# Eight key products in the opening instead of five, value banks emptied ahead of the log decay, and the residual scaled before the last root

**Profiler page.** The page is one execution under the profiler, slowest core; times in us unless marked ns, Lnnn a source line. Parts: engine busy times, 40 slices in busy tenths (PEclk is TensorE's granted clock), DMA queues, the critical chain, the costliest instruction groups (busy, mean ns, idle before and its releaser), DMA issues.

```text
span 519.5 us, 8476 instructions; the slowest of 8 cores (497.5 to 519.5 us)
## 1 busy us (share of the span) xinstructions
PE 484.3 (93%) x3232; PEld 441.8 (85%) x3232; DVE 395.9 (76%) x678; ACT 244.0 (47%) x468; POOL 121.5 (23%) x83
## 2 busy tenths in 40 slices
PE   1578899999999999999999999999999999999994
PEld 1357777778897888889899998999999999999993
DVE  2668646768684898679975887898787878788854
ACT  5245635655153544553567365443434343434343
POOL 2000011002110111011100002466464646463500
PEclk9979888888888888999999999999999999999998
DMA  7999999777765534354127893366555565652002
GB/s 201 318 331 335 298 319 334 246 223 245 249 194 172 163 122 163 122 161 144 42 62 225 263 287 118 115 193 218 177 190 170 196 180 185 187 179 82 2 0 82
DMA packets 27994, 97.32 MB, mean 187 GB/s; under 512 B 3361, under 2 KB 4658, under 8 KB 27698
## 3 DMA queue, kind: packets, MB, share of 16 engines
q1 hardware_dynamic: 27954, 96.78, 58.8%
HBM read 95.72 MB, written 1.05 MB: 186 GB/s over the span
## 4 chain that ended last, share of the span: by engine, by line
PE 86%; DVE 4%; DMA 4%; ACT 3%; issue 1%; SPq 1%; POOL 0%; DVEq 0%; ACTq 0%; POOLq 0%
PE ps L482 19%; PE ps L450 19%; PE ps L452 18%; PE ps L451 18%; DMA raw<-in_ada 4%; PE ps L714 2%; DVE arena L1193 1%; PE ps L733 1%; PE ps L518 1%; PE ps L517 1%; PE ps L624 1%; PE ps L789 1%; SPq L369 1%; PE ps L612 1%; DVE w_lo L1181 1%
## 5 line engine op out<-in xcount | busy, mean ns | idle before, releaser
L1181 DVE TENSOR_TENSOR w_lo<-raw,w_hi 128x1024 fp32r<-128x1024 f32 x82 | 142.0, 1757 | 8.6 <-ACT w_hi L850 8.6
L450 PE MATMUL ps<-h_hi,w_hi 128*128 128x258 f32 x416 | 118.7, 285 | 1.2 <-POOL h_lo L425 0.8
L452 PE MATMUL ps<-h_hi,w_lo 128*128 128x258 f32 x416 | 118.0, 284 | 0.0
L451 PE MATMUL ps<-h_lo,w_hi 128*128 128x258 f32 x416 | 117.7, 283 | 0.0
L482 PE MATMUL ps<-hx,raw 128*128 128x258 f32 (+1 forms) x336 | 94.9, 444 | 2.1 <-ACT arena L934 1.4
L482 PEld LDWEIGHTS ps<-hx,raw 128*128 128x128 f32 x336 | 71.9, 217 | 20.7 <-issue 4.9
L850 ACT ACTIVATE w_hi<-raw 128x1024 fp32r<-128x1024 f32 x82 | 83.3, 1045 | 11.4 <-PE ps L452 8.8
L450 PE MATMUL ps<-km_hi,w_hi 128*128 128x256 f32 x288 | 86.5, 300 | 0.8 <-DVE km_lo L1476 0.8
L451 PE MATMUL ps<-km_lo,w_hi 128*128 128x256 f32 x288 | 82.2, 285 | 0.0
L452 PE MATMUL ps<-km_hi,w_lo 128*128 128x256 f32 x288 | 82.1, 285 | 0.0
L450 PEld LDWEIGHTS ps<-h_hi,w_hi 128*128 128x128 f32 x416 | 79.0, 190 | 2.0 <-issue 1.1
(11 more groups left out here) (186 smaller groups left out, 670.4 us busy)
## 6 DMA issues: line engine op xcount, KB each, us to landing
raw<-in_ada SPq DMA_DIRECT2D x48, 512.0 KB, 9.4
raw<-in_wup SPq DMA_DIRECT2D x44, 512.0 KB, 5.4
raw<-in_win SPq DMA_DIRECT2D x24, 512.0 KB, 6.2
raw<-in_wdown SPq DMA_DIRECT2D x22, 512.0 KB, 4.6
raw<-in_xt SPq DMA_DIRECT2D x14, 512.0 KB, 5.0
raw<-in_xp SPq DMA_DIRECT2D x14, 512.0 KB, 6.7
raw<-in_wout SPq DMA_DIRECT2D x8, 512.0 KB, 4.4
resid<-in_xw SPq DMA_DIRECT2D x1, 1152.0 KB, 18.4
```

What stands on the lines that cost most here:

```text
L450: mm(dst, wh, xh, start=start, stop=False)
L451: mm(dst, wh, xl, start=False, stop=False)
L452: return mm(dst, wl, xh, start=False, stop=stop)
L1181: V.tensor_tensor(w_lo[SLOT[s]][:, 0:n], raw_of(SLABS[s])[:, 0:n], w_hi[SLOT[s]][:, 0:n].bitcast(F32), ALU.subtract).then_inc(sem["lo_dve" ...
```

**Old kernel.**

| what | value |
|---|---|
| time, median of 3 runs | 518.22 us (517.21 to 518.5) |
| the profiled execution's own time | 521.71 us |
| its span, slowest core (1) | 519.5 us, granted clock 0.932 |
| cores 0 to 3, median | 518.7 us, granted clock 0.932 |
| cores 4 to 7, median | 499.2 us, granted clock 0.989 |
| busy on the slowest core: PE, DVE, ACT, POOL | 93%, 76%, 47%, 23% |
| chain that ended last, by engine | PE 86%, DVE 4%, DMA 4%, ACT 3% |
| bytes moved | 97.32 MB, mean 187 GB/s |

**Task.**

```python
c_act = silu(c); mod = c_act @ ada_w + ada_b           # six rows of 1024: shift, scale, gate, twice
h = modulate(rms_norm(x, norm1_g), sh1, sc1)
proj = h @ w_in
q, k, v, g_out, a_lr, u = split(proj)
log_a = log_sigmoid(a_lr @ w_alpha + b_alpha) / 16
o = gla_chunked(q, k, v, log_a)                        # S_t = diag(exp(log_a_t)) S_{t-1} + k_t^T v_t, o_t = q_t S_t
o = rms_norm(o, gla_norm_g) * silu(g_out)
u = u_val * sigmoid(u_gate)
u = causal_depthwise_conv(u, conf_dw_w) + conf_dw_b    # width 31
u = silu(group_norm_tokenwise(u)) @ conf_pw_w + conf_pw_b
x = x + gt1 * (concat([o, u]) @ w_out)
h = modulate(rms_norm(x, norm2_g), sh2, sc2)
z_gate, z_val = split(causal_depthwise_conv(h @ w_up, ffn_dw_w) + ffn_dw_b)   # width 3
x = x + gt2 * ((silu(z_gate) * z_val) @ w_down)
return rms_norm(x, final_g)
```

**Modification.** EARLY goes from 5 to 8: the key products of blocks 5, 6 and 7 move from the loop into the opening. Their slabs are streamed between the shift rows (OPENING), and ScalarE and VectorE take their work in that same order. The early slabs take six split buffers in turn, not two. Products 5 to 7 reuse PSUM banks 0 to 2, which ScalarE has copied out by then, and three more buffers hold them; for that a clearing on GpSimd moves into the loop. Slab `x` 0 comes behind the first own projection's. In the loop ScalarE copies value projections and turned values out ahead of the three functions of the log decay, and VectorE leaves three taps of steps 8 and 9 until behind the log decay. At the end VectorE multiplies the residual with the gain before the root is there, then multiplies two rows at a time with the root; the stores wait for pairs.

```diff
-EARLY = 5
+EARLY = 8
 SLABS = [("xt", i) for i in range(EARLY)] + [("x", i) for i in range(EARLY)]
...
 ADA_FIRST = (5, 4, 2, 2, 2, 1, 1, 0, 0, 0, 0, 0, 0, 0)
-STREAM = [("ada", 8), ("ada", 9), ("xt", 0)] + [("ada", m) for m in range(10, 16)] + [("xt", 1), ("ada", 0), ("ada", 1)]
-STREAM += [("xt", 2), ("ada", 2), ("ada", 3), ("xt", 3)] + [("ada", m) for m in range(4, 8)] + [("x", 0)]
+STREAM = [("ada", 8), ("ada", 9), ("xt", 0)] + [("ada", m) for m in range(10, 16)] + [("xt", 1), ("xt", 2)]
+OPENING = [("ada", 0), ("ada", 1), ("xt", 3), ("ada", 2), ("xt", 4), ("ada", 3), ("ada", 4), ("xt", 5), ("ada", 5), ("xt", 6), ("ada", 6), ("ada", 7)]
+STREAM += OPENING
 _ada = list(range(16, 44))
...
     if _n == 0:
-        STREAM.append(("xt", EARLY - 1))
+        STREAM += [("x", 0), ("xt", EARLY - 1)]
     if _n + 1 < NPRE:
...
 AFTER_X = (0, 1, 4, 5, 2, 3)
-SLOT = [{"xt": _i % 2, "x": 2 + _i % 4}.get(_k, AFTER_X[(_s - NPS) % NS]) for _s, (_k, _i) in enumerate(SLABS)]
+SLOT = [{"xt": _i % (NS if _i < EARLY else 2), "x": 2 + _i % 4}.get(_k, AFTER_X[(_s - NPS) % NS]) for _s, (_k, _i) in enumerate(SLABS)]
 BEFORE = [max((_t for _t in range(_s) if SLOT[_t] == SLOT[_s]), default=None) for _s in range(len(SLABS))]
...
     "y_added sq2 sq2_sum ms2_done ln2 rstd2 h2 edge h2_hi h2_lo scale2_ready "
-    "conv_in conv_mid conv_done silu_done s_prod s_hi s_lo down_done d_added sq3 ms3_done ln3 rstd3 out_ready stored"
+    "conv_in conv_mid conv_done silu_done s_prod s_hi s_lo down_done d_added sq3 ms3_done ln3 rstd3 out_ready x3 stored"
 ).split()
...
         kk += [arena[:, 8 * W + 4 * OUTW + i * (NKA + 1):][:, 0:NKA + 1] for i in range(3)]
+        kk += [arena[:, opening + turns + 2 * OUTW + i * (NKA + 1):][:, 0:NKA + 1] for i in range(EARLY - 5)]
         ends = area(8 * W + 4 * OUTW + 3 * (NKA + 1), KD, EDGE)
...
                     load(resid.rearrange("p k t -> p (k t)"), a["xw"], "xw_in")
-                if name == ("xt", 3):
+                if name == ("ada", 4):
                     load(alpha[:, :], a["alpha"], "alpha_in")
...
             for m in range(KD):
-                sp.wait_ge(sem["out_ready"], m + 1)
+                sp.wait_ge(sem["out_ready"], m // 2 + 1)
                 sp.dma_start(a["out"][m], hx[:, m, HALO:W]).then_inc(sem["stored"], 16)
...
-            nc.gpsimd.memset(arena[:, at_local + 2 * OUTW:][:, 0:4 * OUTW], 0.0).then_inc(sem["zero_set"], 1)
-            pool.wait_ge(sem["zero_set"], 1)
             nc.gpsimd.memset(la_sum[:, :], 0.0).then_inc(sem["la_sum"], 1)
...
                 nc.gpsimd.memset(q_st[rest, head, :], 0.0).then_inc(sem["zero_set"], 1)
-                pool.wait_ge(sem["zero_set"], head + 2)
+                pool.wait_ge(sem["zero_set"], head + 1)
             for n in range(NPRE):
...
                 nc.gpsimd.tensor_tensor(acck[:, :], acck[:, :], kn[n % 2][:, :], ALU.add).then_inc(sem["acck"], 1)
+                if n == EARLY:
+                    nc.gpsimd.memset(arena[:, at_local + 2 * OUTW:][:, 0:4 * OUTW], 0.0).then_inc(sem["zero_set"], 1)
...
                 wh, wl = split_slab(SLAB["xt", n])
-                return three(ps[min(n, 4)][:, 0:NKA], wh[:, k, :], wl[:, k, :], wk_hi[:, k, :], wk_lo[:, k, :], k == 0, k == KD - 1)
+                return three(ps[n % 5 if n < EARLY else 4][:, 0:NKA], wh[:, k, :], wl[:, k, :], wk_hi[:, k, :], wk_lo[:, k, :], k == 0, k == KD - 1)
...
                 pe.wait_ge(*lo_done(SLAB["xt", n]))
+                if 5 <= n < EARLY:
+                    pe.wait_ge(sem["kraw"], n - 4)
                 for k in range(KD):
...
                     pe.wait_ge(sem["kk_done"], n + 1)
-                    nc.tensor.transpose(ps[4][0:LOWRANK + 1, NKA:NKA + P], kk[n % EARLY][:, 256:NKA + 1], ident).then_inc(sem["t_done"], 1)
+                    nc.tensor.transpose(ps[4][0:LOWRANK + 1, NKA:NKA + P], kk[n if n < EARLY else n % 5][:, 256:NKA + 1], ident).then_inc(sem["t_done"], 1)
                 if n >= 2:
...
                 act.wait_ge(sem["a_done"], n + 1)
-                A(kk[n][:, 0:NKA], ps[n][:, 0:NKA], ACT.Copy).then_inc(sem["kraw"], 1)
+                A(kk[n][:, 0:NKA], ps[n % 5][:, 0:NKA], ACT.Copy).then_inc(sem["kraw"], 1)
...
                 A(wk_hi[:, k, :], wk[:, k, :], ACT.Copy, scale=scale1[:, k:k + 1]).then_inc(sem["wk_hi_done"], 1)
-            splits(2)
+            splits(3)
             act.wait_ge(sem["msw_done"], 1)
             rstd(rstd_b[:, :], ps[7][:, 0:W], "lnw_done", "rstdw", 0, 1.0 / D)
-            shift_spread(0)
-            shift_spread(1)
-            splits(3)
-            keys_out(0)
-            window_shifted(0)
-            window_shifted(1)
-            shift_spread(2)
-            shift_spread(3)
-            splits(4)
-            keys_out(1)
-            window_shifted(2)
-            window_shifted(3)
-            shift_spread(4)
-            shift_spread(5)
-            window_shifted(4)
-            window_shifted(5)
-            keys_out(2)
-            for k in (6, 7):
-                shift_spread(k)
+            shifted = [k for k in range(KD)]
+            for kind, i in OPENING:
+                if kind == "xt":
+                    splits(i + 1)
+                    keys_out(i - 3)
+                else:
+                    shift_spread(i)
+                    if 3 <= i < KD - 2:
+                        window_shifted(shifted.pop(0))
+                        window_shifted(shifted.pop(0))
+            for k in shifted:
                 window_shifted(k)
-            token_stats(0)
+            for n in range(EARLY - 4, EARLY - 2):
+                keys_out(n)
             act.wait_ge(sem["bias_done"], 1)
...
             A(mod[:, 0:KD], shb[:, :, 0], ACT.Copy).then_inc(sem["shb_ready"], 1)
-            keys_out(3)
+            token_stats(0)
+            keys_out(EARLY - 2)
             splits(EARLY)
...
                         A(k_in[:, half, :], rot(("zt", half), OUTW), ACT.Identity, bias=v("b_alpha", half)).then_inc(sem["zt_read"], 1)
+                if n == 5:
+                    v_in(2)
+                    v_ready(0)
                 if n == 6:
                     v_in(3)
+                    v_ready(1)
+                if n == 7:
+                    v_ready(2)
+                    v_ready(3)
                 if n == 10:
...
                     v_in(0)
-                if n == 5:
-                    v_ready(0)
-                    v_in(2)
-                if n == 6:
-                    v_ready(1)
-                if n == 7:
-                    v_ready(2)
-                    v_ready(3)
                 if n == 10:
...
-            splits(2)
-            mod_tile(0)
-            mod_tile(1)
-            dve.wait_ge(sem["rstdw"], 1)
-            window_normed(0)
-            window_normed(1)
             splits(3)
-            mod_tile(2)
-            mod_tile(3)
-            window_normed(2)
-            window_normed(3)
-            splits(4)
-            mod_tile(4)
-            mod_tile(5)
-            for k in range(4, KD):
-                window_normed(k)
-            mod_tile(6)
-            mod_tile(7)
+            normed_next = 0
+            for kind, i in OPENING:
+                if kind == "xt":
+                    splits(i + 1)
+                else:
+                    mod_tile(i)
+                    if i == 2:
+                        dve.wait_ge(sem["rstdw"], 1)
+                    for _ in range(2 if 2 <= i < 6 else 0):
+                        window_normed(normed_next)
+                        normed_next += 1
             left = [m for m in ADA_V if 16 <= m < 44]
...
                     dve.wait_ge(sem["acck"], n)
-                V.scalar_tensor_tensor(kn[b][:, :], kk[n % EARLY][:, 0:256], v("valid", n), dec[b][:, :], ALU.mult, ALU.mult)\
+                V.scalar_tensor_tensor(kn[b][:, :], kk[n if n < EARLY else n % 5][:, 0:256], v("valid", n), dec[b][:, :], ALU.mult, ALU.mult)\
                     .then_inc(sem["kn_done"], 1)
...
                     dve.wait_ge(sem["bias_ready"], 1)
-                V.scalar_tensor_tensor(kk[n % EARLY][:, 0:NKA], src, r, bias[:, :], ALU.mult, ALU.add).then_inc(sem["kk_done"], 1)
+                V.scalar_tensor_tensor(kk[n if n < EARLY else n % 5][:, 0:NKA], src, r, bias[:, :], ALU.mult, ALU.add).then_inc(sem["kk_done"], 1)
...
                 if n >= 8:
-                    taps(TAPS_BY[n])
+                    taps(TAPS_BY[n] - (3 if n < 10 else 0))
                 if n < NPRE:
...
                 V.scalar_tensor_tensor(x, m_bank(m), mod[:, 40 + m:41 + m], x, ALU.mult, ALU.add).then_inc(sem["d_added"], 1)
+            dve.wait_ge(sem["sq3"], KD)
+            for m in range(KD):
+                V.tensor_scalar(resid[:, m, HALO:W], resid[:, m, HALO:W], v("final_g", m), None, ALU.mult).then_inc(sem["x3"], 1)
             dve.wait_ge(sem["rstd3"], 1)
-            dve.wait_ge(sem["d_added"], KD)
-            for m in range(KD):
```

(7 more changed lines are left out.)

**Effect.** The kernel now needs 0.97% more time.

| | before | after |
|---|---|---|
| time, median | 517.73 us (4 runs, 517.21 to 518.5) | 523.16 us (4 runs, 520.91 to 524.67) |
| ratio, 95% interval | | 1.0097 (1.0061 to 1.0132): slower |
| slowest core of the profiled execution | 519.5 us at clock 0.932 | 521.4 us at clock 0.919 |
| fastest core of it | 497.5 us at clock 0.989 | 511.2 us at clock 0.945 |

The time of one execution hangs on how the granted clock falls: in later executions the kernel before took anything from 499.56 to 539.24 us.

A forecast was written before the change was run, and what follows sets the result against it. From about 20 to 130 us full DMA engines, and behind them TensorE fed by ScalarE and VectorE splits, set the pace; then TensorE. 3.8 - 1.6 + 1.0 + 0.4 = 3.6 us gained: 514.6 us, range 511.4 to 517.8 us.

The forecast's parts named there:

- Step 1: Opening: 3.8 us of 9.6 us moved TensorE work fills holes from 40 to 60 us; loop starts 5.8 us later.
- Step 2: Loop, steps 5 to 7: 9.6 us come back, except perhaps half of block 7's 3.2 us product, 1.6 us.
- step 4: Loop, steps 8 and 9: three taps put behind the log decay let TensorE go on about 1 us sooner.
- Step 3: Loop: value banks emptied sooner only trade small waits; no gain counted.
- Step 5: End: eight scaled products of 3.26 us become four wider ones, gain multiplied in before the root: 0.4 us gained.
- The strongest way to the other side: Opening: splits leave holes, nothing filled; VectorE gives back two of three products: 3.2 us lost, 521.4 us; slower 0.10.

The follow-up runs named there:

- the late parts alone: Kernel before with only value banks emptied ahead of the log decay, three taps behind it and residual scaled before the last root: 496.2 us on cores of full clock.
- the first set: Unchanged kernel before, run on one chip together with two kernels that each had only part of the change: 497.2 us on 54 cores of full clock.

**Why the prediction was wrong.**

The change was forecast 3.6 us faster and measured 5.4 us slower (517.73 to 523.16 us).

**The main cause.** The opening with eight key products delays the loop by 10.0 us, and the loop gives back only 7.2 us. On cores that kept a mean clock of 0.98 or more the kernel took 500.5 us after and 497.5 us before: 3.0 us. With the new opening alone, on the old loop and the old end, such cores took 503.6 us against 497.2 us; the late parts alone gave 496.2 us. So the loss is the opening's, and the late parts only repair some of it. The other 2.4 us of the 5.4 us lie in how the clock fell, and what made it fall so is open (below). The delay is counted from the root of the window's mean square, early in the opening, to the first log decay, VectorE's last step in the decay of the loop's first block.

**Step 1, TensorE's holes in the opening take up 3.8 us of the 9.6 us moved: wrong.** It is the step that failed most. The holes were there (2.2 us for low parts of slabs, 1.6 us for the bias), but they came from the order in which ScalarE and VectorE hand work to each other, and the new products brought more of such handing over: VectorE sums a modulation row, ScalarE spreads it and only then makes the high part of the next slab, VectorE takes the low part, and TensorE gets its product. ScalarE's waits for the row sums went from 5.7 to 10.1 us, and TensorE's holes stayed 3.9 us (3.3 us for low parts, 0.6 us for the bias). All of the moved work stood on top: TensorE was busy 9.9 us longer ahead of the first log decay, which is 3.3 us for each product and not 3.2 us, and that log decay came 10.0 us later, not 5.8 us. Shown by changing only that order: with each high part made ahead of the row before it, TensorE's 3.3 us of waits vanished, the first log decay came 3.8 us sooner and cores of full clock took 496.5 us, 4.0 us less. In that order it comes 6.2 us later than before, near the forecast's 5.8 us, and on such cores the kernel is 1.0 us faster than before. So holes could take up work of this kind, but not in the order of this change. The DMA engines had room for the three slabs, as forecast: with the high parts sooner ScalarE waited 0.5 us for them.

**Step 2, the loop gives back all but 1.6 us of 9.6 us: the mechanism in part right, the size off.** The loop gave back 7.2 us, 1.0 us of it by the taps of step 4, so 6.2 us came from the products and the emptied banks and 3.4 us were lost, not 1.6 us. Up to the seventh log decay it gained 6.4 us (77.80 us before, 71.41 us after); between the seventh and the eighth nothing (12.0 us before, 12.1 us after): there TensorE now waits 2.4 us for VectorE's query products. What block 7's product costs in the loop was measured by putting it back, with seven early products: the loop from the first to the tenth log decay then takes 0.8 us longer on three cores of one execution and 2.5 us longer on the other five, and the opening is 3.2 to 4.7 us shorter. Cores of full clock took 497.7 us, 2.8 us less than with eight. So between 0.8 and 2.5 us of the product's 3.3 us come back; the forecast half, 1.6 us, lies between the two, and it isn't this product alone that accounts for the 3.4 us.

**Step 3, the value banks emptied sooner only trade small waits: wrong.** With the opening alone TensorE waited 4.7 us in one stretch for copies of value projections and of turned values, and the span between the sixth and seventh log decay was 15.0 us on three cores and 16.6 us on five (15.8 us before); with the banks emptied ahead of the log decay it is 13.0 us. With the old opening there was only 0.6 us of such waiting, and emptying the banks sooner gained 0.1 us there, so it was a wait that the first part of the change makes and the second takes away.

**Step 4, three taps behind the log decay give 1.0 us: right.** Between the eighth and ninth log decay 1.6 us are gained (14.0 to 12.5 us), and 0.6 us lost in the next. On the old opening the same edits gained 1.2 us.

**Step 5, 0.4 us at the end: nothing.** The last products take 2.50 us, not 3.26 us, but the eight stores behind them take 3.8 us to issue either way, and the first is issued 0.7 us, not 0.5 us, behind the start of the first product, since it waits for a pair of rows. From the last root to the end it is 6.5 to 7.0 us before and 6.7 to 7.8 us after.

Added up at full clock: step 1 brought -0.4 us (9.6 less 10.0) in place of 3.8 us, the loop with its taps -2.4 us in place of -0.6 us, the end nothing in place of 0.4 us. That is 2.8 us lost in place of 3.6 us gained; two thirds of the miss are step 1.

**The strongest way to the other side** was named rightly: holes of the splits' own, nothing filled, one product of three lost; it was priced at 521.4 us, and slower was given a chance of 0.10. The trace of the kernel before spoke for it more strongly: it put 2.2 us of the 3.8 us of holes down to waits for the low parts (w_lo), and the work that makes w_lo was what the change added.

```profile
PE ps L450 <- DVE w_lo L1181: 2.2, 2, 1.9
```

**What stays open.** 3.0 us at full clock isn't all of 5.4 us. The rest lies in how the clock fell. In three of the four executions the slowest core had a mean clock of 0.916 to 0.920, and they took 522.89 to 524.67 us; in the fourth it was 0.932, as on cores 0 to 3 in the profile of before (0.930 to 0.934), and that one took 520.91 us, 3.2 us over before. In all four, all eight cores had a mean clock under 0.95, in the profiled one through short stretches at 0.81; of the 44 executions measured later that holds for two, one of either kernel, and in both through clocks of 0.93 and 0.88. The kernel after, executed later, showed the long stretches of the kernel before, on some pairs of cores, and none on others, so a change of pattern by the kernel isn't borne out; what made it wasn't found.

**What to carry to other kernels.**

Before filling a hole on the busiest engine, ask who releases the wait, and whether the added work gives that engine more to do in the same order: here three more products left 3.9 us of holes where there had been 3.8 us, and moving each high part ahead of the spread before it took 3.3 us of them away. Work that moves out of a stage gives its time back only as far as its own engine sets the pace there; moved into a stage that everything waits for, the rest is a loss, so move items one by one and stop at the first that isn't returned: the third product brought 0.8 to 2.5 us for its 3.3 us. Where the times of one kernel scatter by 40 us with the clock, set cores of nearly equal clock side by side: that resolved 3 us here.

**What the runs showed of the hardware.**

Long stretches at a granted clock of 0.81, some 160 us each (235 to 395 us on core 4 of one execution of the kernel after, 80 to 240 us on core 6), fall on pairs of cores (0 and 1, 2 and 3, ...), in other places from one execution to the next; each costs such a core about 19 us (516.4 us against 497.2 us, the medians of the kernel before in the first set). Their clock lies between the two levels of 1.2 and 2.4 GHz. The Trainium skill, TensorE: Matmul & The Clock Gate, Part 1 (Seeing it yourself), tells of a current limiter that holds a die at 13/16 of the clock. 13/16 is 0.8125, and the rows agree with that ratio; in the windows shown, though, cores 4 and 6 of one die are at 0.81 at different times, so by these measurements it isn't the die that is held but a pair. The rows, from 80 to 220 us and from 240 to 380 us, are those of core 4 (clock 0.99, then 0.81) and core 6 (0.81, then 1.00).

A hole of TensorE can cost more than its own length. Core 1 of the kernel after, around the 2.4 us wait:

```profile
155.00:160.00 5.00, 2.61 (x12) 1.72 (x13) 4.92 (x11) 3.25 (x9) 0.72 (x1) 0.86 0.57 193
160.00:165.00 5.00, 5.00 (x29) 4.83 (x29) 4.97 (x11) 3.31 (x8) 0.39 (x1) 0.79 0.48 132
```

Behind the hole the clock is 0.86 and 0.79, and the next key product takes 4.6 us (159.06 to 163.67 us); in the kernel with seven products the same one, with no hole ahead of it and a clock of 1.00, takes 3.3 us (156.08 to 159.37 us). It doesn't follow every hole. Cores 0 and 5 in one execution of the kernel with seven products both stand still for 2.1 us near 138 us, waiting for the same bank:

```profile
138.00:146.00 8.00, 6.40 (x21) 4.86 (x22) 4.83 (x11) 2.21 (x7) 0.53 (x1) 0.79 0.53 197
```

```profile
138.00:146.00 8.00, 5.95 (x31) 4.93 (x32) 5.53 (x13) 3.81 (x10) 0.90 (x1) 1.00 0.73 225
```

On core 0 the clock fell to a mean of 0.79 and the 16 products behind the hole took 5.41 us; on core 5 it stayed at 1.00 and they took 3.72 us. These 1.7 us are the difference between the cores whose loop grew by 2.5 us and those whose loop grew by 0.8 us when the third product was put back.
